# Another order of a hybrid attention layer's steps: local scores ahead of the memory projection, attention first in the output projection, the row of y's rstd a group later

## The chip, the cores and the metric

The kernel runs on the eight cores of one Trainium2 chip. Each core has its own 256 tokens of the 2048 and the 128 tokens before them, and the cores exchange nothing. The time is that of the slowest core, in microseconds (us), and lower is better. TensorE (PE in the profile) multiplies matrices into PSUM, which has eight banks of 512 float32 columns; PEld is its loading of weights. VectorE (DVE), ScalarE (ACT) and GpSimd (POOL) do the rest, SyncE (SP) issues the DMAs.

## What is computed

One layer of a decoder trunk: three parallel groups of heads, each normalised by itself, one output projection, then a SwiGLU feed-forward part.

```python
xn = rms_norm(x, norm_mix); mem_n = rms_norm(mem, norm_mem)
q_a, k_a, v_a, c_h, c_b, c_c, q_m = split(xn @ w_in)            # 8 query heads, 2 kv heads, conv, 4 memory heads
attn_out = sliding_window_attention(norm(q_a), norm(k_a), v_a)  # window 128, ALiBi, sinks, blocks of 128 queries
conv_out = c_b * causal_conv3(c_c * c_h)                        # 256 channels
mem_out  = cross_attention(norm(q_m), mem_n @ w_mem_kv)         # 256 memory tokens
x = x + concat(rms_norm(attn_out), rms_norm(conv_out), rms_norm(mem_out)) @ w_out
h = rms_norm(x, norm_ffn)
x = x + (silu(h @ w_gate) * (h @ w_up)) @ w_down                # 1024 -> 2816 -> 1024
```

## The kernel before

**Work and pieces.** A core's tokens are two tiles t = 0, 1 of 128, and the halo tile before them (slot 0). Every weight is float32 and is used as a high part and a low part: each product takes three matmuls, high x high, low x high and high x low, in `three_passes` (lines 154 to 156). The weights come in 46 pieces of 1 MB, 128 x 2048. SP loads piece i into one of four raw slots, ACT copies it to the high part, `high(i)`, and DVE subtracts to get the low part, `low(i)`. There are three slots for split pieces, so `high(i)` waits until piece i - 3 has been used, and SP's load of piece i until `low(i - 4)` is done. Pieces 4 and 5 are the memory's k and v weights, 6 to 8 the convolution's, 9 to 12 the output projection's, and from 13 on those of the feed-forward part: 13, 14 gate and up of pair 0, 15, 16 gate and up of pair 1, 17 down of pair 0.

**What sets the order.** It is written out by hand, one list of calls for each engine. Every engine runs its list in that order, and semaphores hold it back where it needs another's result. PSUM is planned by hand too: `bank_uses` names for each bank the uses in their order, and the matmuls of a use wait (`wait_free`) until the use before it in the same bank has been read (`emptied` of the bank).

**The attention stage.** The scores of a tile come in units of two heads. Units j = 0 to 3 are the local attention of tile 0, 4 to 7 that of tile 1, 8 and 9 the memory attention of tile 0, 10 and 11 that of tile 1. For unit j: `scores(j, j+1)` on PE, `maxima(j)` on DVE (scale, mask, row maximum), `exps(j)` on ACT, `divide(j)` on DVE, `turn_probs(j)` on PE (transposes into bank 0 or 1), `take_pT(j)` on ACT. `window_values(t)` and `memory_values(t)` multiply with v into the uses pv0, pv1, mpv0, mpv1 of bank 2, and `split_mix` on ACT and `low_mix` on DVE split the result for the output projection. `conv_channels` makes h0, c0, h1, c1, b0, b1 of the convolution; `gate(c)` on DVE reads c and h of half c, `convolve` and `conv_output` follow. `project_mem(i, k)` is one half of the memory projection for memory tile k. `out_conv`, `out_attn` and `out_mem(t, n)` are the parts of the output projection for tile t and column half n. `mean_squares` gives the row's mean square of a group, from which ACT (`roots`) and POOL (`refine`) make the rstd, and `add` on DVE adds rstd x part to x, which so becomes y.

**The feed-forward part.** `turn_y` transposes y, `high_y` and `low_y` split it. `gate_up(p, half, "G" or "U", k)` are 12 matmuls each, eight calls for a pair p, and `down(p, t)` follows a pair later. y is used before its rstd is known: `y_rstd_row` spreads the rstd over a row (two matmuls of ones with diagonals), ACT copies it to yB (`take_y_row`), and `scale_gate(p)` and `hidden(p)` on DVE multiply gate and up by it. Around them ACT has `take_y_row`, `silu(0)`, `high(16)`, `high_hidden(0)`, and DVE `y_diagonals`, `scale_gate(0)`, `low(16)`, `hidden(0)`, `low_hidden(0)`, in this order.

**The start.** PE first multiplies ones by ones (`warm_up`, the three counts in `WARM_UP`: before the first transposes of x, between the first tile's two halves, and before the first projection), without using the result.

## Time and profile before

| | |
|---|---|
| time, median of 3 runs | 329.59 us (329.12 to 359.62) |
| the profiled execution: its own time | 329.51 us |
| its span on the slowest core (core 4) | 327.6 us, so 1.9 us lie around the span |
| spans of the other cores | 320.3 to 326.0 us |
| PE, weight loads, DVE, ACT, POOL busy | 305.9, 270.8, 201.5, 160.6, 18.8 us |
| attention stage on core 4, first scores to first gate_up | 56.7 to 133.5 us |
| y's rstd row to the end | 145.7 to 327.6 us |

In a row of the timeline stand the start, the duration, the engine and line, the operation, what it writes and reads, the shapes and a count of merged instructions; in brackets the idle time of the engine before it and what ended that. A float32 matmul that isn't split shows as two rows.
### The profile page before, as it was taken

The page shows a single profiled execution, that of the slowest core. Times are in us where ns is not written, and L with a number is a line of the kernel's source. Part 1 is how long each engine was busy: PE and PEld are TensorE (multiplying, and loading weights), DVE is VectorE, ACT ScalarE, POOL GpSimd, SP SyncE. Part 2 cuts the span into 40 slices and gives each one's busy share as a digit, 9 for nine tenths or more (in the row PEclk, how much of TensorE's full clock was granted, in tenths as well). Part 3 has the DMA queues.
Part 4 walks back from the last instruction along what each step waited for, and adds up shares of the span by engine and source line. Part 5 has one row for each costly group of instructions (what it writes and reads, how often), then busy time and mean ns, then how long its engine had stood idle before and what let it go on. Part 6 is the DMA issues. An engine that isn't in the chain of part 4 may idle for free.

```text
span 327.6 us, 4878 instructions; the slowest of 8 cores (320.3 to 327.6 us)
## 1 busy us (share of the span) xinstructions
PE 305.9 (93%) x1993; PEld 270.8 (83%) x1993; DVE 201.5 (62%) x272; ACT 160.6 (49%) x236; POOL 18.8 (6%) x67
## 2 busy tenths in 40 slices
PE   5599999999569999869999999999999999999996
PEld 4488888899427787869999999999898989898984
DVE  1385794999978846845855556554545454647353
ACT  2276788876258852655726252434435353434310
POOL 1001131020012210000000000000000000000000
PEclk9769999999978999999999999999999999999999
DMA  6999972432330333134574546463736464550003
GB/s 140 265 336 335 349 264 121 147 135 105 128 130 1 129 131 100 58 128 150 207 267 159 217 146 240 138 248 130 256 130 248 136 226 160 189 198 3 0 2 128
DMA packets 8951, 53.89 MB, mean 165 GB/s; under 512 B 1120, under 2 KB 1248, under 8 KB 3040
## 3 DMA queue, kind: packets, MB, share of 16 engines
q1 hardware_dynamic: 8928, 53.58, 47.0%
q8 instruction: 16, 0.26, 0.4%
q14 instruction: 7, 0.06, 0.1%
HBM read 52.52 MB, written 1.05 MB: 164 GB/s over the span
## 4 chain that ended last, share of the span: by engine, by line
PE 79%; DVE 11%; DMA 3%; ACT 3%; issue 2%; SPq 1%; ACTq 0%; DVEq 0%
PE bank L154 25%; PE bank L155 24%; PE bank L156 24%; DMA x_then_y<-in_x 3%; DVE weights_low L1079 3%; DVE probs L1169 2%; PE bank L387 2%; DVE row_max L1174 2%; DVE probs L1192 1%; ACT weights_high L783 1%; PE bank L544 1%; ACT probs L803 1%; PE bank L533 1%; PE bank L571 1%; PE bank L585 1%
## 5 line engine op out<-in xcount | busy, mean ns | idle before, releaser
L1079 DVE TENSOR_TENSOR weights_low<-weights_raw,weights_high 128x2048 fp32r<-128x2048 f32 x44 | 100.8, 2291 | 45.0 <-ACT weights_high L783 45.0
L783 ACT ACTIVATE weights_high<-weights_raw 128x2048 fp32r<-128x2048 f32 x44 | 84.0, 1914 | 76.4 <-PE bank L156 76.4
L154 PE MATMUL bank<-y_high,weights_high 128*128 128x256 f32 x352 | 99.2, 282 | 0.9 <-DVE y_low L1260 0.9
L155 PE MATMUL bank<-y_low,weights_high 128*128 128x256 f32 x352 | 98.9, 281 | 0.0
L156 PE MATMUL bank<-y_high,weights_low 128*128 128x256 f32 x352 | 98.9, 281 | 0.0
L154 PEld LDWEIGHTS bank<-y_high,weights_high 128*128 128x128 f32 x352 | 66.3, 188 | 1.5 <-issue 1.1
L155 PEld LDWEIGHTS bank<-y_low,weights_high 128*128 128x128 f32 x352 | 66.3, 188 | 0.4
L156 PEld LDWEIGHTS bank<-y_high,weights_low 128*128 128x128 f32 x352 | 66.3, 188 | 0.0
L155 PE MATMUL bank<-weights_low,hid_high 128*128 128x512 f32 x88 | 34.8, 395 | 0.0
L156 PE MATMUL bank<-weights_high,hid_low 128*128 128x512 f32 x88 | 34.8, 395 | 0.0
L154 PE MATMUL bank<-weights_high,hid_high 128*128 128x512 f32 x88 | 34.8, 395 | 0.0
L1283 DVE TENSOR_TENSOR silu_gate<-bank,rstd_row 128x512 f32<-128x512 f32 x11 | 7.6, 691 | 39.2 <-PE bank L156 38.0
L156 PEld LDWEIGHTS bank<-weights_high,hid_low 128*128 128x128 f32 x88 | 16.5, 187 | 4.0
L154 PEld LDWEIGHTS bank<-weights_high,hid_high 128*128 128x128 f32 x88 | 16.5, 188 | 3.6
L155 PEld LDWEIGHTS bank<-weights_low,hid_high 128*128 128x128 f32 x88 | 16.5, 187 | 3.6
L154 PE MATMUL bank<-weights_high,mix_high 128*128 128x512 f32 x32 | 13.9, 436 | 2.7 <-DVE mix_low L1242 2.6
L154 PE MATMUL bank<-weights_high,x_high 128*128 128x512 f32 (+1 forms) x40 | 16.5, 412 | 0.0
L155 PE MATMUL bank<-weights_low,x_high 128*128 128x512 f32 (+1 forms) x40 | 15.8, 395 | 0.0
L156 PE MATMUL bank<-weights_high,x_low 128*128 128x512 f32 (+1 forms) x40 | 15.8, 395 | 0.0
L946 ACT ACTIVATE silu_gate<-silu_gate 128x512 f32<-128x512 f32 x11 | 7.0, 633 | 15.5 <-DVE silu_gate L1283 15.5
L896 ACT ACTIVATE probs<-probs,neg_max 128x257 f32<-128x257 f32 x16 | 8.0, 503 | 12.6 <-DVE neg_max L1175 12.6
L154 PE MATMUL bank<-x_high,weights_high 128*128 128x258 f32 (+1 forms) x48 | 13.8, 287 | 0.0
(203 smaller groups left out, 416.3 us busy)
## 6 DMA issues: line engine op xcount, KB each, us to landing
weights_raw<-in_pieces SPq DMA_DIRECT2D x45, 1024.0 KB, 4.9
mask<-in_masks SPq DMA_DIRECT2D x1, 1536.0 KB, 17.2
weights_raw<-in_pieces SPq DMA_DIRECT2D x4, 256.0 KB, 7.3
mem_rows<-in_mem SPq DMA_DIRECT2D x2, 512.0 KB, 16.3
out<-x_then_y SPq DMA_DIRECT2D x4, 256.0 KB, 2.0
x_then_y<-in_x SPq DMA_DIRECT2D x2, 256.0 KB, 4.7
x_then_y<-in_x SPq DMA_DIRECT2D x1, 512.0 KB, 11.3
halo_rows<-in_x SPq DMA_DIRECT2D x1, 512.0 KB, 13.9
```

The costliest lines, as they stand in the source:

```text
L154: pe.matmul(out, sh, mh, start=start, stop=False)
L155: pe.matmul(out, sh, ml, start=False, stop=False)
L156: return pe.matmul(out, sl, mh, start=False, stop=stop)
L387: last = pe.transpose(use[:, c * P:(c + 1) * P], of[:, (at + c) * P:(at + c + 1) * P], m.ident[:, :])
L533: done = pe.matmul(use[:, n * KEYS:(n + 1) * KEYS], q, keys, start=True, stop=True)
L783: act.activation(weights(m.wh, i), m.raw[:, i % RAW_SLOTS, :], ACT.Copy).then_inc(s.high_ready, 1)
L896: last = act.activation(m.pr[:, h, :], m.pr[:, h, :], ACT.Exp, bias=m.nm[:, h:h + 1], accum_out=m.rs[:, h:h + 1])
L946: act.activation(m.sg[:, :, :], m.sg[:, :, :], ACT.Silu).then_inc(s.silu_ready, 1)
L1079: dve.tensor_tensor(weights(m.wl, i), m.raw[:, i % RAW_SLOTS, :], weights(m.wh, i), ALU.subtract).then_inc(s.low_ready, 1)
L1169: last = dve.scalar_tensor_tensor(out=m.pr[:, h + n, 0:KEYS].rearrange("p (b k) -> p b k", b=2), in0=use[:, n * KEYS:(n + 1) * KEYS].rearr ...
L1174: steps.then_wait(dve.tensor_reduce(m.mx[:, h:h + 2], m.pr[:, h:h + 2, 0:KEYS], AX_X, ALU.max))
L1283: dve.tensor_tensor(m.sg[:, :, :], by_token(use[:, :]), row(), ALU.mult).then_inc(use.emptied, 1)
```

## The change

All five edits move work; the numbers computed are the same.

1. On PE `scores(0, 1)` and `scores(2, 3)` stand ahead of the two halves of the memory projection with piece 5, and the other engines' lists follow: `maxima(0)`, `maxima(1)` ahead of `low(6)`, `exps` ahead of `square_mem` (whose unused output goes to another buffer).
2. `window_values(0)` stands directly behind c1, ahead of `turn_km`, `turn_probs(4, 5)`, `scores(6, 7)`, b0 and b1; it was behind `scores(8, 9)`. `scores` and `turn_probs` lie otherwise too.
3. `out_attn(0, 0)` is the first part of the output projection, ahead of `out_conv(0, 0)`. Pieces 9 and 10 change places (`STORED`), and banks 5, 6 and 7 have other uses in another order. The sums over y begin with attention.
4. `y_rstd_row` stands behind `gate_up(1, 0, "G", 1)`, three pairs of calls later, in bank 0 instead of 4, and a semaphore of its own tells that yB is there.
5. `WARM_UP` is 16, 9, 2 instead of 7, 1, 2.

```diff
--- before.py
+++ after.py
-WARM_UP = 7, 1, 2
+WARM_UP = 16, 9, 2
...
-OUT_CONV, OUT_ATTN, OUT_MEM = 9, (10, 11), 12
+OUT_CONV, OUT_ATTN, OUT_MEM = 10, (9, 11), 12
+STORED = {9: 10, 10: 9}
...
-    order[0] = ["x1a", "a0", "qT0"] + [f"p{j}" for j in range(0, 12, 2)] + ["y0a", "d00"]
+    order[0] = ["x1a", "a0", "qT0"] + [f"p{j}" for j in range(0, 12, 2)] + ["y0a", "ry", "d00"]
     order[2] = ["x2a", "m0a", "m1a", "kv0", "h1", "pv0", "pv1", "mpv0", "mpv1", "y1a", "d10"]
...
-    order[4] = ["x0a", "q2", "mqT"] + [f"s{j}" for j in range(0, 12, 2)] + ["attn10", "mem10"] + ["ry"] + [f"G{p}" for p in range(1, PAIRS, 2)]
-    order[5] = ["x0b", "rB"] + [f"s{j}" for j in range(1, 12, 2)] + ["attn11", "mem11"] + [f"U{p}" for p in range(1, PAIRS, 2)]
-    order[6] = ["a1", "h0", "b0", "conv00", "conv01", "attn00", "mem00"] + [f"G{p}" for p in range(0, PAIRS, 2)]
-    order[7] = ["a2", "kT", "c0", "kmT", "b1", "conv10", "conv11", "attn01", "mem01"] + [f"U{p}" for p in range(0, PAIRS, 2)]
+    order[4] = ["x0a", "q2", "mqT"] + [f"s{j}" for j in range(0, 12, 2)] + ["attn10", "mem10"] + [f"G{p}" for p in range(1, PAIRS, 2)]
+    order[5] = ["x0b", "rB"] + [f"s{j}" for j in range(1, 12, 2)] + ["mem00"] + [f"U{p}" for p in range(1, PAIRS, 2)]
+    order[6] = ["a1", "h0", "b0", "attn00", "conv00", "conv01", "attn01", "mem01"] + [f"G{p}" for p in range(0, PAIRS, 2)]
+    order[7] = ["a2", "kT", "c0", "kmT", "b1", "conv10", "conv11", "attn11", "mem11"] + [f"U{p}" for p in range(0, PAIRS, 2)]
...
-                    sp.dma_start(m.raw[:, i % RAW_SLOTS, :], d["pieces"][i]).then_inc(s.raw_in[i % RAW_SLOTS], 16)
+                    sp.dma_start(m.raw[:, i % RAW_SLOTS, :], d["pieces"][STORED.get(i, i)]).then_inc(s.raw_in[i % RAW_SLOTS], 16)
...
-                    use.wait_free(pe)
                     for t in range(T):
                         last = pe.matmul(use[:, own(t)], m.ones[:, :], m.ydiag[:, t, :], start=True, stop=True)
...
+                            pe.wait_ge(s.yB_ready, 1)
...
                 project_mem(4, 1)
+                scores(0, 1)
                 project_mem(5, 0)
+                scores(2, 3)
+                project_mem(5, 1)
...
-                y_rstd_row()
...
+                                if (p, half, which, k) == (1, 0, "G", 1):
+                                    y_rstd_row()
...
-                    act.activation(m.yB, use[:, 0:TOK], ACT.Copy).then_inc(use.emptied, 1)
+                    act.activation(m.yB, use[:, 0:TOK], ACT.Copy).then_inc(s.yB_ready, 1)
...
-                        U["ry"].wait_read(dve)
+                        dve.wait_ge(s.yB_ready, 1)
```

**TensorE, from c1 of the convolution on.** Before, c1 (into bank 3) is followed by the turns of units 2 and 3, and the first `window_values` into bank 2 comes after the memory scores:

```order
L154 MATMUL bank3<-x_high,weights_high 128x258 [waits emptied3,low_ready]
...
L544 MATMUL bank0<-ident,probs 128x128 [waits emptied0,probs_ready]
...
L533 MATMUL bank4<-kT,qT 128x256 [waits emptied5,emptied4]
...
L498 MATMUL bank7<-ident,mem_kv 128x128 [waits emptied7,km_normed]
...
L154 MATMUL bank6<-x_high,weights_high 128x256 [waits emptied6,low_ready]
...
L154 MATMUL bank7<-x_high,weights_high 128x256 [waits emptied7,low_ready]
...
L544 MATMUL bank0<-ident,probs 128x128 [waits emptied0,probs_ready]
...
L544 MATMUL bank1<-ident,probs 128x128 [waits emptied1,probs_ready]
...
L533 MATMUL bank4<-mem_kT,mem_qT 128x256 [waits emptied4,emptied5,emptied7]
...
L558 MATMUL bank2<-probs_turned,halo_kv 64x512 [waits emptied1,emptied0,emptied2]
```

Now:

```order
L155 MATMUL bank3<-x_high,weights_high 128x258 [waits emptied3,low_ready]
...
L559 MATMUL bank2<-probs_turned,halo_kv 64x512 [waits emptied1,emptied0,emptied2]
...
L499 MATMUL bank7<-ident,mem_kv 128x128 [waits emptied7,km_normed]
...
L545 MATMUL bank0<-ident,probs 128x128 [waits emptied0,probs_ready]
...
L545 MATMUL bank1<-ident,probs 128x128 [waits emptied1,probs_ready]
...
L534 MATMUL bank4<-kT,qT 128x256 [waits emptied5,emptied4]
...
L155 MATMUL bank6<-x_high,weights_high 128x256 [waits emptied6,low_ready]
...
L155 MATMUL bank7<-x_high,weights_high 128x256 [waits emptied7,low_ready]
```

`window_values(0)` has moved ahead of four steps, and still waits for `emptied2`, the use h1 of bank 2.

**DVE, where h1 is read.** The reading of bank 2 is the second row of `gate(1)`, behind the last `divide`, the gate of half 0 and a low part. Before:

```order
L1190 RECIPROCAL row_rcp<-row_sum 128x2 [waits exp_ready]
L1192 TENSOR_SCALAR probs<-probs,row_rcp 128x256 [waits dve_steps]
...
L1079 TENSOR_TENSOR weights_low<-weights_raw,weights_high 128x2048 [waits high_ready]
L1201 TENSOR_TENSOR conv_c<-bank3,rstd_sq_row 128x258 [waits filled3]
L1204 TENSOR_TENSOR conv_u<-bank2,conv_c 128x258 [waits filled2,emptied3]
L1213 TENSOR_SCALAR conv_sum<-conv_u,cols 128x256 [waits emptied2,emptied6]
```

Now:

```order
L1190 RECIPROCAL row_rcp<-row_sum 128x2 [waits exp_ready]
L1192 TENSOR_SCALAR probs<-probs,row_rcp 128x256 [waits dve_steps]
...
L1201 TENSOR_TENSOR conv_c<-bank7,rstd_sq_row 128x258 [waits filled7,emptied5]
L1204 TENSOR_TENSOR conv_u<-bank6,conv_c 128x258 [waits filled6,emptied7]
L1079 TENSOR_TENSOR weights_low<-weights_raw,weights_high 128x2048 [waits high_ready]
L1201 TENSOR_TENSOR conv_c<-bank3,rstd_sq_row 128x258 [waits filled3]
L1204 TENSOR_TENSOR conv_u<-bank2,conv_c 128x258 [waits filled2,emptied3]
L1213 TENSOR_SCALAR conv_sum<-conv_u,cols 128x256 [waits emptied2,emptied6]
```

`gate(0)` has moved behind the divides of units 4 and 5; `gate(1)` is still behind `low(9)`.

**TensorE, the first parts of the output projection.** Before, `out_conv(0, 0)` in bank 6 comes first, behind `window_values(0)`:

```order
L558 MATMUL bank2<-probs_turned,halo_kv 64x512 [waits emptied1,emptied0,emptied2]
...
L154 MATMUL bank6<-weights_high,mix_high 128x512 [waits emptied6,convl_ready,low_ready]
...
L585 MATMUL bank3<-cols,mix_sq 128x1 [waits emptied3,mix_folded]
...
L154 MATMUL bank7<-weights_high,mix_high 128x512 [waits emptied7]
...
L544 MATMUL bank0<-ident,probs 128x128 [waits emptied0,probs_ready]
```

Now `out_attn(0, 0)` is first, and `out_conv(0, 0)` follows in the same bank after scores and turns:

```order
L586 MATMUL bank3<-cols,mix_sq 128x1 [waits emptied3,mix_folded]
L155 MATMUL bank6<-weights_high,mix_high 128x512 [waits emptied6,emptied2,low_ready]
...
L534 MATMUL bank4<-mem_kT,mem_qT 128x256 [waits emptied4,emptied5,emptied7]
...
L545 MATMUL bank0<-ident,probs 128x128 [waits emptied0,probs_ready]
...
L545 MATMUL bank1<-ident,probs 128x128 [waits emptied1,probs_ready]
...
L155 MATMUL bank6<-weights_high,mix_high 128x512 [waits emptied6,convl_ready,low_ready]
...
L586 MATMUL bank3<-cols,mix_sq 128x1 [waits emptied3,mix_folded]
...
L155 MATMUL bank7<-weights_high,mix_high 128x512 [waits emptied7]
```

Bank 6 holds attn00 ahead of conv00 now.

**DVE, where attn00 is read** (the `x_then_y` row is `add("attn", 0, 0)`), in the new order:

```order
L1178 TENSOR_REDUCE row_max<-bank4 128x2 [waits filled4]
L1180 SCALAR_TENSOR_TENSOR neg_max<-row_max,rstd_q 128x2 [waits dve_steps]
L1178 TENSOR_REDUCE row_max<-bank5 128x2 [waits filled5]
...
L1190 RECIPROCAL row_rcp<-row_sum 128x2 [waits emptied4]
L1192 TENSOR_SCALAR probs<-probs,row_rcp 128x256 [waits dve_steps]
...
L1190 RECIPROCAL row_rcp<-row_sum 128x2 [waits emptied5]
L1192 TENSOR_SCALAR probs<-probs,row_rcp 128x256 [waits dve_steps]
...
L1253 SCALAR_TENSOR_TENSOR x_then_y<-bank6,rstd_attn,x_then_y 128x512 [waits filled6,newton_done]
L1143 TENSOR_SCALAR mean_sq_conv<-bank3 128x2 [waits filled3]
```

The add stands behind `divide(9)`, the last three rows before it.

**TensorE around y's rstd row.** Before, it stands between G and U of the second half of pair 0:

```order
L154 MATMUL bank6<-y_high,weights_high 128x256 [waits yl_ready]
...
L651 MATMUL bank4<-rstd_diagonals,ones 128x128 [waits emptied4,ydiag_ready]
L651 MATMUL bank4<-rstd_diagonals,ones 128x128
...
L154 MATMUL bank4<-y_high,weights_high 128x256 [waits emptied4,low_ready]
...
L154 MATMUL bank5<-y_high,weights_high 128x256 [waits emptied5]
...
L154 MATMUL bank4<-y_high,weights_high 128x256 [waits low_ready]
```

Now:

```order
L155 MATMUL bank6<-y_high,weights_high 128x256 [waits yl_ready]
...
L155 MATMUL bank4<-y_high,weights_high 128x256 [waits emptied4,low_ready]
...
L650 MATMUL bank0<-rstd_diagonals,ones 128x128 [waits ydiag_ready]
L650 MATMUL bank0<-rstd_diagonals,ones 128x128
L155 MATMUL bank5<-y_high,weights_high 128x256 [waits emptied5]
...
L155 MATMUL bank4<-y_high,weights_high 128x256 [waits low_ready]
```

It has moved behind G of the first half of pair 1; ahead of the piece that `low(16)` makes (the last row) one call pair is left.

## Rows read from the trace of the kernel before

**Rows 1.** Page: busy time, share of the span and instructions of each engine.
```profile
PE 305.9 (93%) x1993; PEld 270.8 (83%) x1993; DVE 201.5 (62%) x272; ACT 160.6 (49%) x236; POOL 18.8 (6%) x67
```

**Rows 2.** Timeline of TensorE, core 4.
```profile
0.98 3.36 PE L382 MATMUL bank<-ones 128*128 128x128 f32 x14 [0.98 <-POOL ones L1450]
...
15.88 1.97 PE L387 MATMUL bank<-ident,x_then_y 128*128 128x128 f32 x8 [3.54 <-DMA x_then_y<-in_x]
...
56.72 1.13 PE L533 MATMUL bank<-kT,qT 64*128 64x256 f32 x8
...
76.75 1.13 PE L533 MATMUL bank<-kT,qT 64*128 64x256 f32 x8
...
78.22 0.36 PE L154 MATMUL bank<-x_high,weights_high 128*128 128x256 f32 x1
...
88.74 1.13 PE L533 MATMUL bank<-mem_kT,mem_qT 64*128 64x256 f32 x8 [3.71 <-DVE probs L1169]
...
89.80 1.84 PE L558 MATMUL bank<-probs_turned,halo_kv 128*64 128x512 f32 x4
...
95.97 0.47 PE L154 MATMUL bank<-weights_high,mix_high 128*128 128x512 f32 x1 [2.62 <-DVE mix_low L1242]
...
107.44 0.50 PE L154 MATMUL bank<-weights_high,mix_high 128*128 128x512 f32 x1
...
111.84 1.09 PE L571 MATMUL bank<-probs_turned,mem_kv 128*64 128x128 f32 x16
...
128.77 0.60 PE L387 MATMUL bank<-ident,x_then_y 128*128 128x128 f32 x4
...
133.53 0.36 PE L154 MATMUL bank<-y_high,weights_high 128*128 128x256 f32 x1 [0.89 <-DVE y_low L1260]
...
145.71 0.71 PE L651 MATMUL bank<-rstd_diagonals,ones 128*128 128x128 f32 x4 [2.98 <-DVE rstd_diagonals L1267]
```

**Rows 3.** Timeline of DVE, core 4.
```profile
54.46 2.29 DVE L1079 TENSOR_TENSOR weights_low<-weights_raw,weights_high 128x2048 fp32r<-128x2048 f32 x1 [4.10 <-ACT weights_high L783]
...
57.89 0.88 DVE L1169 SCALAR_TENSOR_TENSOR probs<-bank,rstd_q,mask 128x256 f32<-128x256 f32 x2 [1.05 <-PE bank L533]
...
82.60 0.62 DVE L1213 TENSOR_SCALAR conv_sum<-conv_u,cols 128x256 f32<-128x256 f32 x2
...
86.00 0.88 DVE L1169 SCALAR_TENSOR_TENSOR probs<-bank,rstd_q,mask 128x256 f32<-128x256 f32 x2
...
93.08 0.88 DVE L1227 TENSOR_TENSOR conv_out<-bank,conv_sum 128x256 f32<-128x256 f32 x2
...
99.84 0.63 DVE L1192 TENSOR_SCALAR probs<-probs,row_rcp 128x256 f32<-128x256 f32 x2
...
101.96 1.12 DVE L1235 SCALAR_TENSOR_TENSOR mix_low<-bank,cols,mix_high 128x128 fp32r<-128x128 f32 x4
...
107.20 0.75 DVE L1253 SCALAR_TENSOR_TENSOR x_then_y<-bank,rstd_conv,x_then_y 128x512 f32<-128x512 f32 x1
```

**Rows 4.** Windows of core 4: length, busy, granted clock, DMA share, GB/s.
```profile
15.88:23.69 7.81, 7.81 (x26) 0.63 0.98 331
86.00:102.00 16.00, 10.64 (x42) 0.79 0.21 68
```

**Rows 5.** Timeline of ACT, core 4: end of the exps of unit 9.
```profile
98.79 0.21 ACT L899 ACTIVATION_READ_ACCUMULATOR probs<-bank,neg_max,rstd_q 128x1 f32 x1
```

**Rows 6.** Timeline of ACT, then DVE, core 4, after y's rstd row.
```profile
146.86 1.28 ACT L946 ACT_TABLE_LOAD   x1
...
148.69 1.90 ACT L783 ACTIVATE weights_high<-weights_raw 128x2048 fp32r<-128x2048 f32 x1
...
152.83 0.68 DVE L1288 TENSOR_TENSOR up_scaled<-bank,rstd_row 128x512 f32<-128x512 f32 x1
...
156.75 2.29 DVE L1079 TENSOR_TENSOR weights_low<-weights_raw,weights_high 128x2048 fp32r<-128x2048 f32 x1 [1.11 <-ACT weights_high L783]
```

**Rows 7.** One window of core 1, the same columns as rows 4.
```profile
129.00:146.20 17.20, 14.22 (x106) 0.90 0.38 122
```

162 lines of the change are left out of this document (79 added, 83 removed).

## The prediction

> **What bounds the kernel now.** I read the page's busy shares first: TensorE is busy for 93% of the span [rows 1], so the time is TensorE's own work plus its gaps, and a change of order can only move gaps. Next the timeline of TensorE on core 4, the slowest. Its gaps stand in brackets, and there are few: at the start waits for x, the last of 3.54 us before 15.88; in the attention stage 3.71 us before 88.74 and 2.62 us before 95.97; 2.98 us before the row of y's rstd at 145.71, the last one of note [rows 2]. Then the timeline of DVE: between 57.89 and 82.60 it has hardly a gap [rows 3]. In this stretch DVE, not TensorE, sets the pace, and TensorE's two gaps are its waits for DVE. Last the granted clock. After each long gap TensorE runs for a while at 1.2 instead of 2.4 GHz. On core 4 the mean was 0.79 over 86 to 102 us, so 0.21 x 2 x 16 = 6.7 us at the low level for two gaps, 3.4 us each, which costs half of that, 1.7 us. After the 3.54 us gap at the start it was 0.63 over 7.81 us: 5.8 us low, a cost of 2.9 [rows 4]. So a gap of that size costs its length and 1.7 to 2.9 us more.
>
> **Part 1: scores(0, 1) ahead of project_mem(5, 0).** One block of 12 matmuls now follows the first scores. DVE's maxima(0) started 1.17 us after scores(0, 1), which started at 56.72. The block is 2.8 us long (12 x 0.235, the 18 matmuls from 107.44 to 111.84 give 4.4), so maxima(0) starts at 55.1 instead of 57.9 [rows 2, 3]. No work is added. But low(6), 2.2 us, stood before maxima(0) at 54.46, in DVE's idle time; now it stands inside the chain, as the mean of the memory tokens does (0.1). The chain from maxima(0) to the end of gate(1) took 57.9 to 82.5. It holds the same pieces otherwise: six maxima, six divides, three lows, two gates. So gate(1) ends at 55.1 + 24.6 + 2.2 + 0.1, less a wait of 0.4 for exps that falls away: 81.5. The head start is nearly eaten.
>
> **Part 2: window_values(0) moved forward, behind c1.** It writes bank 2, whose use before it is h1, and h1 is freed by gate(1). In the new order TensorE reaches it with exactly the work behind it that it has before scores(6, 7) now, so at 76.7 [rows 2]. Bank 2 comes free at 81.5: a stall of **4.8 us** that the old order doesn't have (there b0, b1, turn_km and scores stand in between). Queued behind it are turn_km, turn_probs(4, 5) and scores(6, 7), and DVE's maxima(6) waits for these scores. After it the clock will be low. I take 2.5 us for that, between the 1.7 and the 2.9 and nearer to the latter, since the gap is the longest. window_values(0) itself then takes 3.6 us, as it did at the low clock from 89.80 to 93.35, and turn_km, the two turns and the scores 2.4 + 0.7. scores(6, 7) are done at 88.2.
>
> **Part 3: attention's part of the output projection first.** out_conv(0, 0) now shares bank 6 behind attn00, so it waits for add("attn", 0, 0), and that stands on DVE behind divide(9). DVE from maxima(6) to the end of conv_output took 86.00 to 93.96; low_mix("pv0") (1.0) is now inside: 88.2 + 8.0 + 1.0 = 97.2. From the end of conv_output to the end of exps(9) it took 93.96 to 99.00, over ScalarE [rows 3, 5]: 102.2. Then divide(9) with 0.75 and the add with 0.75: bank 6 is free at **103.7**. TensorE meanwhile has b0, b1 and two turns (78.22 to 85.03, 6.8), mean_squares and out_attn(0, 0) (0.3 + 2.9) and scores (1.1): it arrives at 99.3 and stalls for **4.4 us**, with 1.7 of low clock after it. Old: out_conv(0, 0) started at 95.97 and gate_up at 133.53, 37.6 us later. In the new order 4.1 us of this are already done (out_attn(0, 0), its mean square, two turns). The low clock after the gap is contained in both. From 128.77 to 133.53 three transposes (1.4) and six matmuls (1.5) took 4.8 us; the new order puts out_mem between the turns of y, which I take to hide all 1.9 of waiting. So gate_up starts at 103.7 + 37.6 - 4.1 - 1.9 = 135.3, **1.8 us later** than now. In this stretch I find other waits within a microsecond of being met (bank 6 for out_conv(0, 1), low(12) for out_mem(0, 0)). They are priced at nothing, and each microsecond by which DVE is later than here is one lost. The swap of pieces 9 and 10 changes which bytes are loaded, not how many. Nothing waits on it.
>
> **Part 4: the row of y's rstd behind G of the second group.** The gap of 2.98 us goes: TensorE does 5.6 us of work first, and the diagonals are ready by then. What is late next is the piece behind it. take_y_row, the table load for silu (1.28 us), silu(0) and high(16) stand in a row on ScalarE, and DVE's low(16) behind scale_gate(0), all released by this row. From the start of the row at 145.71 to the end of low(16) at 152.8 it took 7.1 us [rows 2, 6]. Now TensorE has the row (0.5) and only gate_up(1, 0, "U") (2.8) before gate_up(1, 1) needs low(16), where it had 8.9 us of work: a stall of 7.1 + 0.1 - 3.3 = **3.9 us** in place of 2.98. Its low clock: none at core 4's 2.98 us, but core 1 shows 0.90 over 17.2 us there, 3.4 us low [rows 7], and both gaps of rows 4 had it. I take 1.7, of the possible 0 to 2.9. low(17), 6.1 us after low(16) [rows 6], is needed after 5.6 us; the low clock covers that. Part 4: 3.9 + 1.7 - 3.0 = **+2.6 us**.
>
> **Part 5: warm-ups 16, 9, 2 for 7, 1, 2.** 17 more matmuls of 0.43 us at the low clock (the row at 0.98: 14 passes, two a matmul, in 3.36), half of that at the high one [rows 2]: 3.6 to 7.3 us of TensorE time. On core 4 it lies before the wait for the second tile, which landed at 15.88 after 3.54 us of idling. At worst (turn of the first half at 8.0, then 3.8 for nine warm-ups, 2.7 for the transposes and two warm-ups, 2.6 for six matmuls) it overruns by 1; at best the clock stays up across the wait and 2.9 is gained. I take 0, since the wait is for a DMA and the idling before it gets no shorter when TensorE is faster. square_mem into another buffer and the semaphore for yB: nothing.
>
> **Sum.** Profiled time 329.51 (span 327.6 and 1.9 around it; the median is 329.59, so no correction): 329.5 + 1.8 + 2.6 = **333.9 us**, 1.3% more. A measurement of this kernel tells about 2% (6.6 us) from no change.
>
> **Rivals.**
> (a) DVE's head start is kept. If bank 2 were free when TensorE comes (gate(1) done by about 77.7, which keeps the clock up), nothing of part 2 is paid and the stage gains the 2.8 of part 1 and the 1.9 of part 3: 329.5 - 4.7 + 2.6 = 327.4. For it: DVE bounds the stage. Against it: its pieces add up to 81.5 with no idle time to take out. 9%; together with (b) 321.8, 4%.
> (b) Part 4 works: low(16) is in time, so 329.5 + 1.8 - 3.0 = 328.3. That needs high(16) 3.9 us earlier, against the order in which ScalarE stands. 13%.
> (c) The warm-ups keep the clock up over the DMA wait: 2.9 less, 331.0. The row against it is the 0.63 after 3.54 us of idling. The Trainium skill, TensorE: Matmul & The Clock Gate (Part 1: The HAM clock gate), says that the throttled clock is the default and activity releases it, which is the case for more warm-ups. By that rule the low stretch from 15.88 would go and the sum would be 331.0; by the row, in which idling came between, it stays. 12%.
> (d) Slower by over 2%: the low clock lasts after each of the three stalls as long as it did at the start, 2.9 us each in place of 2.5, 1.7 and 1.7: +2.8, 336.7. It decides from about two of the three on. 15%.
> My forecast has 47%, from 332 (no low clock in part 4) to 336.
>
> **Range and chances.** 327 to 337.5 leaves out the 4% of (a) with (b) and the far ends, and holds the bounds of the low clock. Faster by over 2% (under 323.0): 321.8 and a little more, 0.06. Slower (over 336.2): (d) and the upper end of the forecast, 0.18. Within 2%: 0.76.
>
> **What the changed profile would show.** On TensorE a gap of 4 to 5.5 us before the matmuls of window_values(0), released by DVE's conv_u; one of 4 to 5 us before out_conv(0, 0), released by DVE's x_then_y; none before the row of y's rstd; one of 3.5 to 4.5 us before gate_up(1, 1), released by weights_low; granted clock at half after each. No gap before scores(8, 9) and none of 2.6 for mix_low. I am wrong if the first of these gaps is under 2 us (then DVE's chain was shorter than I added up), or if the third is missing.

## Result and profile after

The changed kernel takes 341.91 us (median of 4 runs, 340.47 to 359.47), the kernel before beside it 329.36 us. The ratio is **1.037, 95% interval 1.033 to 1.041**: slower, by 12 us. The prediction was 333.9 us with a range to 337.5, so it had the sign and a third of the size. In some runs two or more cores, at times all eight, ran mainly the feed-forward part at a lower granted clock than the others; such cores and runs are left out wherever a time or a ratio stands below, and "no ratio" stands where too few runs are left.

The first lines of the page of the profiled execution (341.99 us): span, busy times, then the granted clock in 40 slices.

```profile
span 340.2 us, 4950 instructions; the slowest of 8 cores (333.9 to 340.2 us)
PE 313.4 (92%) x2027; PEld 277.7 (82%) x2027; DVE 201.5 (59%) x272; ACT 160.7 (47%) x236; POOL 23.5 (7%) x67
PEclk9989999995958989999799999999999999999999
```

TensorE's share of busy time hardly differs from [rows 1], and its busy time is 7.5 us longer. The 34 more instructions are warm-ups and are the smaller part of that: up to the wait for the second tile TensorE is busy for 10.9 us instead of 8.1. The larger part, 4.5 us, lies between the memory projection and `gate_up`, the same matmuls at a lower clock. A share of busy time hides such a cost. The waits show more. This is the list of TensorE's waits on core 3, the slowest: sum, count, longest.

```profile
PE bank L155 <- DVE x_then_y L1253: 6.0, 2, 3.9
PE bank L559 <- DVE conv_u L1204: 5.5, 1, 5.5
PE bank L155 <- DVE weights_low L1079: 3.7, 1, 3.7
...
PE bank L155 <- DVE conv_out L1227: 2.8, 1, 2.8
PE bank L388 <- DVE x_then_y L1253: 1.2, 1, 1.2
```

The timeline of TensorE on core 3, where they lie (it answers to [rows 2]; helper lines of TensorE are one higher now):

```profile
15.28 1.17 PE L388 MATMUL bank<-ident,x_then_y 128*128 128x128 f32 x8 [3.40 <-DMA x_then_y<-in_x]
...
45.06 0.48 PE L155 MATMUL bank<-weights_high,mem_high 128*128 128x512 f32 x1
...
80.33 1.97 PE L559 MATMUL bank<-probs_turned,halo_kv 128*64 128x512 f32 x4 [5.52 <-DVE conv_u L1204]
...
85.61 1.14 PE L534 MATMUL bank<-kT,qT 64*128 64x256 f32 x8
...
95.52 0.76 PE L155 MATMUL bank<-weights_high,mix_high 128*128 128x512 f32 x1 [2.77 <-DVE conv_out L1227]
...
100.90 1.41 PE L534 MATMUL bank<-mem_kT,mem_qT 64*128 64x256 f32 x8
...
107.22 0.47 PE L155 MATMUL bank<-weights_high,mix_high 128*128 128x512 f32 x1 [3.88 <-DVE x_then_y L1253]
...
118.34 0.62 PE L155 MATMUL bank<-weights_high,mix_high 128*128 128x512 f32 x1 [2.12 <-DVE x_then_y L1253]
...
141.47 0.66 PE L388 MATMUL bank<-ident,x_then_y 128*128 128x128 f32 x4 [1.16 <-DVE x_then_y L1253]
...
143.83 0.36 PE L155 MATMUL bank<-y_high,weights_high 128*128 128x256 f32 x1
...
158.54 0.60 PE L650 MATMUL bank<-rstd_diagonals,ones 128*128 128x128 f32 x4
...
165.69 0.39 PE L155 MATMUL bank<-y_high,weights_high 128*128 128x256 f32 x1 [3.71 <-DVE weights_low L1079]
```

80.33 is `window_values(0)`, 95.52 `out_attn(0, 0)`, 100.90 `scores(8, 9)`, 107.22 `out_conv(0, 0)`, 118.34 `out_conv(0, 1)`, 158.54 the row of y's rstd, 165.69 the wait before `gate_up(1, 1)`. The gap at 95.52 stands in no step of the prediction, and those at 118.34 and 141.47 it priced at nothing. DVE on core 3, the other side of the same waits (it answers to [rows 3]):

```profile
53.31 0.88 DVE L1169 SCALAR_TENSOR_TENSOR probs<-bank,rstd_q,mask 128x256 f32<-128x256 f32 x2 [3.95 <-PE bank L534]
...
79.75 0.43 DVE L1204 TENSOR_TENSOR conv_u<-bank,conv_c 128x258 f32<-128x258 f32 x1
...
91.30 2.28 DVE L1079 TENSOR_TENSOR weights_low<-weights_raw,weights_high 128x2048 fp32r<-128x2048 f32 x1
...
94.95 0.88 DVE L1227 TENSOR_TENSOR conv_out<-bank,conv_sum 128x256 f32<-128x256 f32 x2
...
102.34 0.69 DVE L1178 TENSOR_REDUCE row_max<-bank 128x2 f32<-128x512 f32 x1 [4.54 <-PE bank L534]
...
106.32 0.75 DVE L1253 SCALAR_TENSOR_TENSOR x_then_y<-bank,rstd_attn,x_then_y 128x512 f32<-128x512 f32 x1
...
115.89 0.69 DVE L1178 TENSOR_REDUCE row_max<-bank 128x2 f32<-128x512 f32 x1 [5.87 <-PE bank L545]
...
117.54 1.41 DVE L1253 SCALAR_TENSOR_TENSOR x_then_y<-bank,rstd_conv,x_then_y 128x512 f32<-128x512 f32 x2
```

In one stretch both engines wait for each other in turn: TensorE for `conv_out`, then DVE 4.54 us for `scores(8, 9)`, TensorE 3.88 us for the add, DVE 5.87 us for TensorE again (`maxima(10)` waits for `turn_probs(8)`, since unit 10 takes over the place of unit 8's probs), TensorE 2.12 us for the next add. These two gaps of DVE are 10.4 us. On core 4 before, its longest one between the first maxima and `gate_up` was 2.1 us. Up to `gate(1)` DVE is as busy as before: one gap of 0.43 us between 53.31 and 79.75.

**Two stretches.** For all comparisons I cut each core's timeline at two rows. M runs from the first matmul of `project_mem(4, 0)` (45.06 above) to the first of `gate_up` (143.83), F from there to the end of the span. Medians over the cores, the extremes in brackets:

| | M, us | F, us | ratio to before |
|---|---|---|---|
| before | 86.4 (85.5 to 88.5) | 194.2 (194.0 to 195.7) | |
| after | 97.3 (94.6 to 99.0) | 196.3 (196.3 to 196.4) | 1.037 |

So by the medians 10.9 us are lost in M, 2.1 in F; the slowest core, which makes the time, needn't be the median one in either. M starts at another time on each core (45.06 on core 3 here, 46.84 on core 4 before), and this differs between cores by more than between the kernels.

**The clock.** Cores 4 and 7 have an M of 99.0 and 94.6 us with the same long waits. Two windows of each of cores 3 and 7: length, busy, granted clock, DMA share, GB/s.

```profile
core 3: us, PE busy (x), PEclk, DMA share, GB/s
80.00:100.00 20.00, 16.90 (x89) 0.76 0.31 106
100.00:120.00 20.00, 14.00 (x63) 0.84 0.00 0
...
core 7: us, PE busy (x), PEclk, DMA share, GB/s
80.00:100.00 20.00, 15.30 (x104) 0.97 0.23 84
100.00:120.00 20.00, 15.39 (x79) 0.91 0.01 1
```

Core 3 ran at 1.2 GHz for 0.24 x 2 x 20 = 9.6 us of the first window and 6.4 of the second, core 7 for 1.2 and 3.6. Half of the difference of 11.2 us is 5.6 us of work not done, against a difference in M of 98.8 - 94.6 = 4.2 (the windows don't cover quite the same work). The same stalls cost over 4 us more or less by the clock that the core is granted after them, and the time of the kernel is that of the unluckiest core.

The whole of M on cores 3 and 7, then on core 4 before:

```profile
45.06:143.83 98.77, 83.31 (x480) 0.90 0.31 110
...
42.96:137.55 94.59, 78.59 (x479) 0.96 0.32 112
...
46.84:133.53 86.69, 78.83 (x479) 0.96 0.34 120
```

M can be split by such rows into TensorE's gaps, the part that the clock took (1 less the granted clock, times M) and the rest. Medians over the cores:

| | M, us | gaps | clock | rest |
|---|---|---|---|---|
| before | 86.4 | 7.6 | 3.5 | 75.1 |
| after | 97.3 | 16.0 | 6.8 | 74.0 |

So 8.4 us of the loss are idle TensorE and 3.3 the lower clock. Their sum is 0.8 more than the loss, as a low clock inside a gap is counted twice. The clock has two digits, so a clock term is good to 0.5 us.

### The profile page after: what moved, and what is told of

Its sections match the earlier page's. It is cut to its first block, busy times and chain, and to the rows that moved or that the text cites. A ratio compares the mean times of both kernels' runs of the same rounds, so it can differ in the third digit from the quotient of the medians.

```text
span 340.2 us, 4950 instructions; the slowest of 8 cores (333.9 to 340.2 us)
## 1 busy us (share of the span) xinstructions
PE 313.4 (92%) x2027; PEld 277.7 (82%) x2027; DVE 201.5 (59%) x272; ACT 160.7 (47%) x236; POOL 23.5 (7%) x67
## 4 chain that ended last, share of the span: by engine, by line
PE 82%; DVE 8%; DMA 3%; issue 2%; ACT 2%; SPq 1%; POOL 1%; DVEq 0%; ACTq 0%
PE bank L155 25%; PE bank L156 25%; PE bank L157 25%; DMA x_then_y<-in_x 3%; DVE weights_low L1079 3%; PE bank L388 2%; PE bank L534 2%; PE bank L559 2%; DVE probs L1169 1%; DVE x_then_y L1253 1%; DVE probs L1192 1%; DVE row_max L1174 1%; PE bank L545 1%; ACT probs L898 1%; DVE row_max L1178 1%
## 5 line engine op out<-in xcount | busy, mean ns | idle before, releaser
L1079 DVE TENSOR_TENSOR weights_low<-weights_raw,weights_high 128x2048 fp32r<-128x2048 f32 x44 | 100.8, 2291 | 41.7 <-ACT weights_high L782 41.7
L155 PEld LDWEIGHTS bank<-y_high,weights_high 128*128 128x128 f32 x352 | 67.1, 191 | 4.4 <-DVE weights_low L1079 3.9
L156 PEld LDWEIGHTS bank<-y_low,weights_high 128*128 128x128 f32 x352 | 67.0, 190 | 0.4
L157 PEld LDWEIGHTS bank<-y_high,weights_low 128*128 128x128 f32 x352 | 67.1, 191 | 0.0
L155 PE MATMUL bank<-weights_high,hid_high 128*128 128x512 f32 x88 | 34.7, 395 | 0.0
L1283 DVE TENSOR_TENSOR silu_gate<-bank,rstd_row 128x512 f32<-128x512 f32 x11 | 7.6, 692 | 41.4 <-PE bank L157 37.7
L155 PE MATMUL bank<-weights_high,mix_high 128*128 128x512 f32 x32 | 15.6, 488 | 8.8 <-DVE x_then_y L1253 6.0
L155 PEld LDWEIGHTS bank<-weights_high,mix_high 128*128 128x128 f32 x32 | 7.2, 226 | 10.8 <-issue 7.1
L156 PE MATMUL bank<-weights_low,x_high 128*128 128x512 f32 (+1 forms) x40 | 15.5, 387 | 0.0
L156 PE MATMUL bank<-weights_low,mix_high 128*128 128x512 f32 x32 | 14.7, 460 | 0.0
L157 PE MATMUL bank<-weights_high,mix_low 128*128 128x512 f32 x32 | 14.6, 456 | 0.0
```

Of the source, the lines that this page charges most:

```text
L155: pe.matmul(out, sh, mh, start=start, stop=False)
L156: pe.matmul(out, sh, ml, start=False, stop=False)
L157: return pe.matmul(out, sl, mh, start=False, stop=stop)
L1079: dve.tensor_tensor(weights(m.wl, i), m.raw[:, i % RAW_SLOTS, :], weights(m.wh, i), ALU.subtract).then_inc(s.low_ready, 1)
L1283: dve.tensor_tensor(m.sg[:, :, :], by_token(use[:, :]), row(), ALU.mult).then_inc(use.emptied, 1)
```

## Experiments

Eighteen kernels were run. Each was timed beside the kernel before on the same chip; the table has M and F of each (F of the cores that count), the sections the edits.

| kernel | ratio (95%) | M, us | F, us |
|---|---|---|---|
| a1 changed, row back | no ratio | 96.1 | 195.6 |
| a2 before, row alone | no ratio | 86.6 | none |
| a3 before, warm-ups alone | 1.001 (0.994 to 1.008) | 86.5 | 194.9 |
| a4 before, scores alone | no ratio | 90.2 to 95.2 | 195.5 |
| b1 changed, conv_output early | 1.029 (1.023 to 1.034) | 95.8 | 196.4 |
| b2 changed, adds early | 1.028 (1.023 to 1.032) | 94.1 | 196.9 |
| b3 changed, gates early | 1.025 (1.021 to 1.030) | 94.5 | 196.3 |
| b4 changed, filler | 1.030 (1.026 to 1.034) | 94.6 | 196.4 |
| c1 changed, b1 to b3 | no ratio | 89.1 | 196.4 |
| c2 before, row, piece 16 early | 0.982 (0.977 to 0.987) | 86.3 | 191.0 |
| d1 changed, window_values(0) back | no ratio | 94.3 | none |
| d2 changed, scores(8, 9) first | no ratio | 91.5 | 196.4 |
| e1 c2, maxima early | 0.980 (0.976 to 0.985) | 85.0 | 190.9 |
| e2 row alone again | 1.006 (1.001 to 1.011) | 86.6 | 197.3 |
| e3 scores alone again | no ratio | 90.2 | 194.8 |
| d5 changed, all mends | 0.993 (0.990 to 0.997) | 89.4 | 190.9 |
| f1 scores alone, keys' mean later | no ratio | 90.3 | 196.2 |
| f2 changed, output part mended | 1.019 (1.014 to 1.023) | 93.0 | 196.5 |

### One part alone, or one part undone

**a1: the changed kernel, the row in its old place.**

```diff
-                for which in "GU":
-                    for k in range(2):
-                        gate_up(0, 1, which, k)
+                gate_up(0, 1, "G", 0)
+                gate_up(0, 1, "G", 1)
+                y_rstd_row()
+                gate_up(0, 1, "U", 0)
+                gate_up(0, 1, "U", 1)
...
-                                if (p, half, which, k) == (1, 0, "G", 1):
-                                    y_rstd_row()
```

> The changed kernel with the row of y's rstd back where it stood, ahead of U of the second half of pair 0 (its bank 0 and its semaphore stay). Theory A (the row's move costs time, since low(16) comes late): the gap of 3.7 us before gate_up(1, 1) goes, one of about 3 us before the row comes back, and the low clock after the longer gap goes with it: 2 to 3 us less than the changed kernel's 341.9, so 339 to 340. Theory B (the move does what it says and all of the loss lies in the attention stage): 3 us more, 345.

The gaps in M are those of the changed kernel to 0.1 us, as they must be (M itself is 94.6 to 98.9 us over the cores); F is 195.6 on all six cores that count, against 196.3. The 2.98 us wait before the row is back and the one of 3.7 us is gone. By F the row in its new place therefore costs 0.7 us, or 2.1 against the median F of 194.2 before: the sign of theory A, and less than its 2 to 3 us. Five of eight cores have an F of 194.0 to 194.4 before, at a granted clock of 1.00 around the row. Cores 1, 5 and 7 have 195.4 to 195.7, at 0.90 over the 17.2 us of [rows 7]. Which F a core gets goes with whether the clock falls after the 2.98 us.

**a2 and e2: the kernel before with the row moved, alone.**

```diff
-                y_rstd_row()
...
+                                if (p, half, which, k) == (1, 0, "G", 1):
+                                    y_rstd_row()
```

> The kernel before with nothing changed but the row of y's rstd, behind G of the first half of pair 1, with bank 0 and a semaphore for yB. Theory A (low(16) late): a gap of 3.7 us before gate_up(1, 1) in place of 2.98 before the row, and 1.7 us of cost from the low clock: 2.0 to 2.6 us slower than before, 331.4 to 332. Theory B: 3 us faster, 326.4.

> Once more the kernel before with the row of y's rstd alone behind G of the second group, for a time undisturbed. By the traces at hand the stretch from gate_up to the end is 196.35 us with the row moved and 194.07 or 195.6 with it in its old place. Theory A, the wait of 3.7 us for low(16) takes the place of the 2.98 us and always has its low clock behind it: 1 to 2 us more than before, ratio 1.003 to 1.007. Theory B, as priced before the result: 2.6 us more, ratio 1.008.

a2 gave no time. e2 did: ratio 1.006, so +1.9 us. F in its profile is 197.3 against 194.2, 1.0 more than in the changed kernel with the same one wait; where this 1.0 comes from is open. Instead of the wait before the row each core has one before `gate_up(1, 1)`, core 3:

```profile
150.97 0.58 PE L154 MATMUL bank<-y_high,weights_high 128*128 128x256 f32 x1 [3.70 <-DVE weights_low L1079]
```

The ratio fits the theory that names 1.003 to 1.007; the interval doesn't exclude the 1.008 of the prediction.

**a3: the kernel before with warm-ups 16, 9, 2.**

```diff
-WARM_UP = 7, 1, 2
+WARM_UP = 16, 9, 2
```

> The kernel before with the warm-ups 16, 9, 2 and nothing else. Theory A (the wait for the second tile's DMA ends last at the start): within 1 us of before, 328.5 to 330.4. Theory B (the clock stays up through the start): the low stretch behind 15.88 us is gone or shorter, 1.5 to 2.9 us faster, 326.5 to 328. Theory C (the warm-ups run at the low clock and hold up the first projection): 1 to 2 us slower.

Ratio 1.001, and the interval is 2.3 us to either side: the warm-ups cost nothing and bring nothing that can be measured, and 2.9 us less is ruled out. The profile says why. On core 3 the clock was at its full level up to the wait for the tile (2.83 us here) and low behind it:

```profile
0.00:14.29 14.29, 10.48 (x68) 1.00 0.79 212
14.29:21.30 7.01, 7.01 (x30) 0.76 1.00 296
```

**a4, e3 and f1: the kernel before with the four scores ahead of the halves of piece 5, alone.** f1 has `km_means`, `low(8)` and `gate(0)` behind `maxima(4)` and `(5)` as well, as the changed kernel has.

```diff
                 project_mem(4, 1)
+                scores(0, 1)
                 project_mem(5, 0)
+                scores(2, 3)
+                project_mem(5, 1)
...
-                scores(0, 1)
-                project_mem(5, 1)
-                scores(2, 3)
...
                 q_means()
+                maxima(0)
+                maxima(1)
                 low(6)
+                divide(0)
+                divide(1)
...
-                maxima(0)
-                maxima(1)
-                low(7)
-                divide(0)
-                divide(1)
                 maxima(2)
                 maxima(3)
+                low(7)
```

ScalarE's exps move ahead accordingly.

> The kernel before with only the first two pairs of scores moved ahead of the memory projection's piece 5, with what belongs to it on ACT and DVE (maxima of units 0 and 1 ahead of low(6), exps ahead of square_mem, whose unused output goes to another buffer); from b0 of the convolution on everything as before. Theory A (DVE sets the pace, and low(6) moves into its chain): maxima(0) starts 2.8 us earlier against the end of the first half of the projection, 2.3 us of it are eaten by low(6) and the mean, so 0.5 to 1 us faster, 328.4 to 328.9. Theory B (the head start is kept): 2.8 us faster and the gap of 3.7 us before the memory scores under 1.5 us with its low clock gone, 325 to 326.6.

> Once more the kernel before with scores(0, 1) and scores(2, 3) alone ahead of the two halves of piece 5 (and the maxima and exps with them), for a time undisturbed. Theory A, by the undisturbed cores of the run at hand: the stretch from the memory projection to gate_up is 90.2 us against 86.2, ratio 1.010 to 1.014: the scores alone already cost 4 us. Theory B, as priced before the result: DVE has the same chain, nearly all of the head start is eaten and nothing is lost, ratio 0.996 to 1.001.

> The kernel before with scores(0, 1) and (2, 3) alone ahead of the halves of piece 5, and on DVE the mean of the memory keys, low(8) and gate(0) behind maxima(4) and (5), as in the changed kernel. Theory A, the 4 us of the run before were DVE's wait of 3.0 us for ScalarE's squares and what followed from it: the stretch from the memory projection to gate_up is back at 85 to 87 us, ratio 0.995 to 1.003. Theory B, the earlier scores as such cost that much, since each maxima and exps ahead of the splits delays a piece: 89 to 91 us, ratio 1.008 to 1.014.

M is 90.2 us in e3, 3.8 more than before, and in a4 the same on the cores that count. The two times of e3 that count are 331.7 and 332.8 us, beside 328.7. In e3 DVE on core 3 waits for ScalarE's squares of the memory keys:

```profile
65.39 0.69 DVE L1118 TENSOR_REDUCE sum_sq_km<-mem_k_sq 128x8 f32<-128x512 f32 x1 [2.99 <-ACT mem_k_sq L877]
```

f1 takes this wait away, and M stays at 90.3, with times of 334.0 us twice beside 328.6: theory B by M, and the time is higher than its 1.008 to 1.014. But its trace (core 2) shows another wait in its place, for the exps of unit 4, which ScalarE's list of before has behind other things:

```profile
74.74 0.17 DVE L1191 RECIPROCAL row_rcp<-row_sum 128x2 f32<-128x2 f32 x1 [3.52 <-ACT probs L896]
```

So neither kernel does the first edit as the change does it. The changed kernel has neither wait, and its `gate(1)` ends 35.1 us after the start of M. On core 4 before it was 82.5 - 46.84 = 35.7. What these three runs show is that the earlier scores with two other lists half changed cost 4 us of M, in e3 2.3 of them gaps and 1.9 the clock (0.94 over M for 0.96). What the first edit costs or gains when all lists are changed in step was not run by itself.

### The places of the new waits

**b1: conv_output ahead of low(10) and two divides.** `out_attn(0, 0)` waited 2.77 us for it.

```diff
                 low_mix("pv0", range(0, 4), 0, "attn0")
+                conv_output()
                 low(10)
                 divide(6)
                 divide(7)
-                conv_output()
```

> The changed kernel with conv_output ahead of low(10), divide(6) and divide(7) on DVE, so that bank 6 (behind b0) is free sooner for out_attn(0, 0). Theory A, the stalls: the 2.77 us wait of out_attn(0, 0) for conv_out goes (low(10) and two divides, 2.2 + 1.4 us, stood ahead of it) and its low clock with it; scores(8, 9) come sooner, but low(10) and the divides are as much later, and the wait of out_conv(0, 0) for the add of attn00 falls by 0 to 3 us: 336 to 340 us. Theory B, DVE's total bounds the stage: the wait only moves to turn_probs(6) or window_values(1), and the time stays at 341 to 343.

1.029, 2.8 us less than the 1.037 of the changed kernel, and 337.6 us is inside theory A's range. The wait before `out_attn(0, 0)` is gone, but a part of theory B came as well: the one before `out_conv(0, 0)` is longer (core 5).

```profile
100.56 0.77 PE L155 MATMUL bank<-weights_high,mix_high 128*128 128x512 f32 x1 [4.93 <-DVE x_then_y L1253]
```

**b2: the adds ahead of the maxima.**

```diff
                 group_means("attn0")
+                add("attn", 0, 0, None)
                 maxima(8)
                 maxima(9)
...
-                add("attn", 0, 0, None)
                 group_means("conv")
+                add("conv", 0, 0, "attn")
+                add("conv", 1, 0, None)
                 maxima(10)
                 maxima(11)
-                add("conv", 0, 0, "attn")
-                add("conv", 1, 0, None)
```

> The changed kernel with DVE's add of attn00 ahead of maxima(8) and (9), and the two adds of conv ahead of maxima(10) and (11). Theory A: out_conv(0, 0) needs only that add, so its wait of 3.88 us and the low clock behind it go, and so does the 2.12 us before out_conv(0, 1); the maxima shift by 0.75 to 1.5 us, which costs up to 1.5 us at turn_probs(8): 341.9 - 6.0 - 2 = 334 to 337 us. Theory B, the wait is TensorE's order itself (scores(8, 9) come late because out_attn(0, 0) stands ahead of them): the gaps are paid again at turn_probs(8) or out_mem, and the time is 339 to 342.

337.8 us, 1.028, between the two theories. The wait before `out_conv(0, 0)` is gone and the one before `out_conv(0, 1)` is down to 0.4 us, and 3.5 us came back further on, before the first `memory_values` (core 5):

```profile
112.72 1.97 PE L572 MATMUL bank<-probs_turned,mem_kv 128*64 128x128 f32 x16 [3.49 <-DVE mix_low L1235]
```

**b3: gate(0) and gate(1) ahead of divide(4), divide(5) and low(9).**

```diff
                 low(8)
+                gate(0)
+                gate(1)
                 divide(4)
                 divide(5)
-                gate(0)
                 low(9)
-                gate(1)
```

> The changed kernel with gate(0) and gate(1) on DVE ahead of divide(4), divide(5) and low(9), so that bank 2 is free sooner for window_values(0). Theory A: the gates end some 3.6 us sooner (two divides of 0.7 and low(9) of 2.2), the 5.52 us wait before window_values(0) falls to 1.5 to 2.5 us, and some of its low clock goes: 336 to 339 us. Theory B: low(9) and the divides are now late for c1's pieces and turn_probs(4), the same sum of waits stands at other places: 341 to 343.

336.4 us, the number of theory A, with the mechanism of theory B. The wait before `window_values(0)` fell from 5.5 to 1.5, the one before `out_attn(0, 0)` rose from 2.8 to 6.0 (core 3):

```profile
74.68 1.08 PE L559 MATMUL bank<-probs_turned,halo_kv 128*64 128x512 f32 x4 [1.49 <-DVE conv_u L1204]
...
91.17 0.77 PE L155 MATMUL bank<-weights_high,mix_high 128*128 128x512 f32 x1 [6.04 <-DVE conv_out L1227]
```

The gaps in M add up to 15.2 us (1.49, 6.04, 3.89, 2.12, 0.54, 1.16), as good as the 15.5 of the changed kernel, and M is still 2.8 us shorter. What was saved can then only be time at the low clock: core 3 was granted 0.83 and 0.91 over 80 to 100 and 100 to 120 us, where the changed kernel's core 3 had 0.76 and 0.84.

**b4: 16 matmuls of ones into a free bank ahead of window_values(0).** They are 3.5 us of work inside the wait.

```diff
                 conv_channels("c1", 7, 1, conv_toks)
+                U["p4"].wait_free(pe)
+                for _ in range(16):
+                    pe.matmul(U["p4"][:, 0:P], m.ones[:, :], m.ones[:, :], start=True, stop=True)
                 window_values(0)
```

> The changed kernel with 16 extra matmuls of ones by ones (128x128) on TensorE ahead of window_values(0), into a bank that is free, so that TensorE has work while it waits for bank 2. The wait as such stays (the extra work lies inside it). Theory A, a stall costs its length and a low clock after it: window_values(0) and what follows run at the full clock, the time falls by 1.5 to 3 us, 339 to 340.5. Theory B, what follows is paced by DVE in any case: scores(6, 7) come up to 2 us sooner but the waits behind them grow by as much, and the time stays at 341.5 to 342.5.

1.030: 2.4 us gained by work that computes nothing, give or take 1.9 by the two intervals. It can only be the clock, since `window_values(0)` starts no sooner, 35.3 us after the start of M as in the changed kernel. Core 3, the filler and what follows, then two windows as above:

```profile
72.73 3.73 PE L717 MATMUL bank<-ones 128*128 128x128 f32 x32
78.43 1.08 PE L559 MATMUL bank<-probs_turned,halo_kv 128*64 128x512 f32 x4 [1.96 <-DVE conv_u L1207]
...
80.00:100.00 20.00, 15.46 (x100) 0.91 0.24 89
100.00:120.00 20.00, 15.22 (x79) 0.91 0.00 1
```

The granted clock is 0.91 in both windows, where it was 0.76 and 0.84. Theory A: the time, 338.2 us, is a little less than its range. It is in line with the prediction's 2.5 us for this low clock, on average: core 0 of b4 still has an M of 99.0 us at a clock of 0.91, cores 4 and 7 have 93.2 and 93.0 at 0.98.

**c1: b1, b2 and b3 together.**

> The changed kernel with all three mends of DVE's order at once (gates ahead of two divides and low(9), conv_output ahead of low(10), the adds ahead of the maxima). Each alone left 1.025 to 1.029 of the time before, against 1.037. Theory A, each took away a stall of its own: the gains add up, 1.037 - 0.012 - 0.009 - 0.009 = 1.007, about 331 us. Theory B, DVE's work from maxima(0) to the adds bounds the stage and TensorE's order puts the scores that DVE waits for behind its stalls: the waits that one mend removes come back at the next place (so it was with the first and the third alone), and 1.018 to 1.024 is left, 334.5 to 336.5 us, with over 9 us of gaps on TensorE between the memory projection and gate_up.

M is 89.1 us, 8.2 less than the changed kernel, and its one time that counts is 331.8 us. Theory A: the gains of the three add up (1.5, 3.2 and 2.8 us of M alone). Together they leave 10 us of gaps, on most cores the longest 3.5 us before `memory_values`.

**d1: window_values(0) behind scores(6, 7) again.**

```diff
-                window_values(0)
                 turn_km()
                 turn_probs(4)
                 turn_probs(5)
                 scores(6, 7)
+                window_values(0)
```

> The changed kernel with window_values(0) behind scores(6, 7) again instead of directly behind c1 (ScalarE's split of its result moved accordingly); all else as changed. Theory A, what hurts is what is queued behind the wait for bank 2: scores(6, 7) and so maxima(6) come 6 us or more sooner, the wait itself falls from 5.5 to 2 to 3 us, conv_out and the add of attn00 come sooner and the stage is shorter by 3 to 6 us: 335 to 338 us. Theory B, DVE sets the pace without it (its chain up to the gates isn't touched, and it is idle for only 3.2 us before maxima(6)): 339 to 341 us.

M is 94.3, 3.0 less. The wait of 5.5 us is gone on three cores and 0.8 us on five, but `turn_km` now comes 2.1 us before GpSimd has scaled its keys, and the wait before `out_attn(0, 0)` is 3.4 to 4.1. It has no ratio; by M the gain is at the foot of theory A's 3 to 6 us.

**d2: scores(8, 9) ahead of the mean square and out_attn(0, 0).**

```diff
+                scores(8, 9)
                 mean_squares("attn0", (0,), MEAN_A, (0,))
                 out_attn(0, 0)
-                scores(8, 9)
```

> The changed kernel with scores(8, 9) on TensorE ahead of the mean square of attn0 and out_attn(0, 0), which wait for conv_output. Theory A (DVE's 4.5 us of idling before maxima(8) is there because scores(8, 9) stand behind out_attn(0, 0) and its 2.8 us wait): maxima(8) and all behind it come 4 to 5 us sooner, the wait before out_conv(0, 0) falls from 3.9 to 0 to 1, the time by 3.5 to 6 us: 335 to 337.5 us. Theory B: the wait before out_attn(0, 0) is followed at once by turn_probs(6) and out_conv(0, 0), and divide(8) and the add are held by exps(8) in any case: 339 to 341 us.

Two lines give M 91.5, 5.8 less, the most of any single mend; its one time that counts is 335.6. Theory A in size. The detail is otherwise than it said: the wait before `out_conv(0, 0)` only falls from 3.9 to 3.2, and `out_conv` starts sooner since everything ahead of it does (core 3, where M starts at 41.26).

```profile
91.53 0.47 PE L155 MATMUL bank<-weights_high,mix_high 128*128 128x512 f32 x1 [1.52 <-DVE conv_out L1227]
...
98.61 0.47 PE L155 MATMUL bank<-weights_high,mix_high 128*128 128x512 f32 x1 [3.17 <-DVE x_then_y L1253]
```

From the start of `out_attn(0, 0)` it is 7.1 us to `out_conv(0, 0)`; in the changed kernel it is 11.7, of which the scores are 1.3 and the low clock 2.5.

**f2: d2 and b2 together**, the places of the prediction's failed step only.

> The changed kernel with two mends in the output projection only: scores(8, 9) ahead of the mean square of attn0 and out_attn(0, 0) on TensorE, and DVE's adds ahead of the maxima. The wait of 5.5 us before window_values(0), the row of y's rstd and the warm-ups stay as changed. Theory A, the failed step accounts for the missing 10 us: the stretch from the memory projection to gate_up falls from 97 to 86 to 89.5 us, and the kernel to 1.001 to 1.013 of before. Theory B, DVE is bound in this stretch whatever the order, and the waits only move to memory_values and turn_probs(8): 91 to 94 us, 1.018 to 1.026.

M 93.0, ratio 1.019: the numbers of theory B. It gains 4.3 us in M, less than d2 alone, though not by the time: 334.4 and 334.8 us beside d2's one of 335.6. The add of attn00 is no longer late, but `memory_values` waits 3.5 us for `low_mix`, which DVE reaches late in turn. So mending the failed step's places brings back some 4 us of M, or 6 of the time, of the 10 that it had missed. The rest comes back in part as other waits: the gaps in M add up to 13.2 us in f2 and 14.0 in d2, for 16.0 in the changed kernel and 7.6 before, and fall to 10.4 in c1 and 8.7 in d5.

### Better than both

**c2: the kernel before, the row moved as in e2, and the split of piece 16 ahead of it.**

```diff
                 high(15)
+                high(16)
                 take_y_row()
                 silu(0)
-                high(16)
...
                 y_diagonals()
+                low(16)
                 scale_gate(0)
-                low(16)
```

> The kernel before with the row of y's rstd alone behind G of the second group, and with high(16) ahead of take_y_row and silu(0) on ScalarE and low(16) ahead of scale_gate(0) on DVE. Theory A (piece 16 was late only because its split stood behind the row): the wait of 3.7 us before gate_up(1, 1) goes and none takes its place, 2.98 us and some low clock less than before: 324.5 to 326.5 us if before is 328.6. Theory B: scale_gate(0) and hidden(0), now later, are late for down(0, 0) or for the banks of the next G and U, and a wait of 1 to 3 us comes there: 327 to 329.5 us.

0.982, 323.1 us beside 328.7, so 5.6 less than before and better than theory A's number. F is 190.8 to 191.5 us over the cores: the wait before the row is gone and none took its place. That is 3.2 us by the medians, and about 4.5 on the three cores that had over 195; the rest of the 5.6 is open. `low(16)` is done before `scale_gate(0)` is released (core 3):

```profile
140.52 2.29 DVE L1079 TENSOR_TENSOR weights_low<-weights_raw,weights_high 128x2048 fp32r<-128x2048 f32 x1
144.27 0.69 DVE L1283 TENSOR_TENSOR silu_gate<-bank,rstd_row 128x512 f32<-128x512 f32 x1 [1.46 <-ACT rstd_row L942]
```

In the changed kernel it is the other way round, with ScalarE's table load and copy between (core 3, ScalarE, then DVE; it answers to [rows 6]):

```profile
159.58 1.28 ACT L945 ACT_TABLE_LOAD   x1
...
161.41 1.90 ACT L782 ACTIVATE weights_high<-weights_raw 128x2048 fp32r<-128x2048 f32 x1
...
163.34 2.29 DVE L1079 TENSOR_TENSOR weights_low<-weights_raw,weights_high 128x2048 fp32r<-128x2048 f32 x1 [3.05 <-ACT weights_high L782]
```

**e1: c2, with maxima(6) and (7) ahead of convolve on DVE.**

```diff
-                convolve()
                 maxima(6)
                 maxima(7)
-                low(10)
+                convolve()
+                conv_output()
                 divide(6)
                 divide(7)
-                conv_output()
                 low_conv()
+                low(10)
```

> The kernel before with the row alone moved and the split of piece 16 early (0.982 of the time before), and on DVE maxima(6) and (7) ahead of convolve and conv_output, low_conv ahead of low(10). convolve, 3.4 us of DVE, stands just ahead of the maxima for which scores(8, 9) wait 3.7 us. Theory A: this wait and its low clock go, the one before out_conv(0, 0) stays at 1 to 3 us: 3 to 5 us less, 318 to 320 us (0.968 to 0.973). Theory B, DVE's sum up to low_conv is the same, so out_conv(0, 0) waits for as much as is gained before it: 321.5 to 323.5 us.

0.980, which c2's interval holds too: theory B. The 3.7 us wait of `scores(8, 9)` is gone and the one before `out_conv(0, 0)` is 5.1 us instead of 1.5 to 2.7. M is 1.3 us shorter, perhaps since one stall has one low clock behind it and two have two (three of eight cores have 0.98 over M, in c2 all have 0.96); this was not shown.

**d5: the changed kernel with every mend** (b1, b2, b3, d1, d2 and the early split of piece 16).

> The changed kernel with every mend so far: gates, conv_output and the adds earlier on DVE, window_values(0) behind scores(6, 7), scores(8, 9) ahead of out_attn(0, 0), the split of piece 16 ahead of take_y_row and scale_gate(0). Theory A, the cost of the change lay in these places alone: the stage from the memory projection to gate_up falls from 97 us to 84 to 87 and the rest to 191: 320 to 324 us. Theory B, the scores ahead of piece 5 cost 4 us that none of them mends: the stage stays at 88 to 91, 325 to 328 us.

0.993, in theory B's 325 to 328 us. F is the 190.9 of c2, but M is 89.4 against 86.3. The changed order of the attention stage, mended wherever a wait was found, still is 3 us behind the old one. Split as above, 1.1 of the 3 us are gaps (8.7 for 7.6) and 1.9 the lower clock (5.4 for 3.5); the rest is 75.1 in both. M on core 3:

```profile
44.06:133.21 89.15, 80.36 (x480) 0.94 0.33 117
```

So nothing in the new order is slow beyond its waits and the clock that goes with them.

## Why the prediction was wrong

**Part 1 held.** `maxima(0)` starts 8.25 us after the start of M, `gate(1)` ends 35.1 after it; the prediction had 55.1 and 81.5 on core 4, so 8.3 and 34.7. The first edit was not run alone in the form that the change has, so this rests on the changed kernel's own rows.

**Part 2 held.** The gap before `window_values(0)` is 5.5 us for 4.8, released by `conv_u`, and b4 puts its low clock at 2.4 for 2.5. That the two are so close is in part luck, as this cost differs by core. `scores(6, 7)` are done 41.7 us after the start of M, for 41.4.

**Part 3 failed.** It had `out_conv(0, 0)` start at 103.7 and `gate_up` at 135.3, so 56.9 and 88.5 us after the start of M. On core 3 they start 62.2 and 98.8 after it: 5.3 us are lost up to `out_conv(0, 0)`, 5.0 behind it. The step that failed is "TensorE meanwhile has b0, b1 and two turns (78.22 to 85.03, 6.8), mean_squares and out_attn(0, 0) (0.3 + 2.9) and scores (1.1): it arrives at 99.3". It counted work and no wait. But attn00 stands in bank 6 behind b0, which `conv_output` reads, and DVE has `low(10)` and two divides ahead of that. The prediction even worked out the time at which `conv_output` ends (97.2, 50.4 us after the start of M; measured 50.8), and used it for ScalarE's exps alone. So `out_attn(0, 0)` started 2.0 us later than the sum had it, 50.5 for 48.5, and took 5.4 us at the low clock for 2.9. `scores(8, 9)`, which DVE waits for, stand behind it: 4.5 us late, and 0.8 more up to the add. d2 shows that this is the place: the scores moved ahead, nothing else, gives back 5.8 us in M, and `out_conv(0, 0)` starts 57.4 us after the start of M on core 3, where the prediction had it at 56.9. f2 shows that it is not the whole of it. In the 5.0 us behind `out_conv(0, 0)` the failed part is the sentence that priced bank 6 for `out_conv(0, 1)` at nothing while saying that each microsecond DVE is later is one lost. It was 2.12 us, and 1.16 us were left before the turns of y where the prediction had hidden all. The remaining 1.7 us are mostly low clock, of which it had none here beyond that of before: 0.91 over these 36.6 us takes 3.3, where 0.95 over 37.6 us took 1.9.

**Part 4 held.** The wait before `gate_up(1, 1)` is 3.71 us for 3.9, none is left before the row, and F is 2.1 us longer for +2.6. With e2, +1.9. (The row has moved behind two pairs of calls, the 5.6 us of the prediction, not behind three.)

**Part 5 held**: 1.001 in a3. After the wait of 3.40 us at the start the granted clock was 0.75 from 15.28 to 22.00, so 3.4 us low where it had been 5.8 [rows 4]. That is 1.2 us at best, less than a3's interval can tell from nothing. Rival (c) with its 2.9 us fell. Weighed against the rule of the Trainium skill, TensorE: Matmul & The Clock Gate (Part 1: The HAM clock gate), by which activity releases the throttled clock, the row and a3 decide. What the page says is borne out in another place: in b4 the filler inside the wait took 2.4 us off, where more of it ahead of a wait, at the start, took nothing that can be measured.

**The rivals.** (a) and (b) didn't happen in the changed kernel. (b) asked for `high(16)` 3.9 us earlier; c2, which moves it ahead, has no wait there. (d), 336.7, named the right sign and a cost that was there, more low clock than in the sum, but capped at three stalls. There were six.

**The sum.** On the slowest core: -1.8 for an earlier start of M than in the profile of before (the tile landed 0.6 us sooner, and 1.2 us less was lost at the low clock behind it), +10.3 that part 3 missed, -0.3 in part 4. That is 8.2, and 341.99 - 333.9 is 8.1.

## What to carry to other kernels

When an operation is put first, list everything that its output buffer and its inputs wait for, in the new order, and check each against the time at which the engine arrives; a free buffer is to be shown, not assumed. Sum waits with the clock that follows them, and expect part of a mended wait to come back at the next place of the chain. A late small result is often late by what stands ahead of it in a list: swapping two independent steps (piece 16's split and the row's copy) turned a move that cost 2 us into one that gained 5.6.

## What the runs showed of the hardware

Useless work in a stall can pay: 16 matmuls of ones in a wait of 5.5 us took 2.4 us off the kernel. And equal stalls don't cost the same on equal cores: with one list of waits M ran from 94.6 to 99.0 us over the eight cores, at granted clocks over M of 0.96 and 0.90. And after the same wait of 2.98 us in the kernel before, the clock was 0.90 over 17.2 us on three cores and at its full level on five.
